# A product's copy between the halves of an exponential, combinations and turnings ahead of decode scores, and a norm's sum in two additions

**Profiler page.** How to read it: one execution, slowest core, us unless ns; L and a number is a source line. 1 busy time by engine, 2 the same in 40 slices (tenths; PEclk the granted TensorE clock), 3 DMA queues, 4 the chain that set the end, 5 groups by cost and what they waited for, 6 DMA issues and landing times.

```text
span 609.7 us, 11732 instructions; the slowest of 8 cores (604.2 to 609.7 us)
## 1 busy us (share of the span) xinstructions
PE 581.6 (95%) x4782; PEld 528.5 (87%) x4782; DVE 274.7 (45%) x693; ACT 198.6 (33%) x445; POOL 80.4 (13%) x106
## 2 busy tenths in 40 slices
PE   2999999999999999999999999999999899999995
PEld 2999998888788788888788788988899899999995
DVE  2783886522364325642465425744562722222002
ACT  4783245234225223323243323424344200001110
POOL 2020102121123322232222211000000000000000
PEclk9998999999999999999999999999999899999999
DMA  7997417533265848788463625249977478888980
GB/s 199 316 313 248 140 28 226 190 124 120 70 187 184 226 145 244 224 224 260 139 205 114 214 76 176 84 130 316 293 259 251 159 265 276 284 276 288 298 278 37
DMA packets 34869, 123.24 MB, mean 202 GB/s; under 512 B 5776, under 2 KB 9520, under 8 KB 31824
## 3 DMA queue, kind: packets, MB, share of 16 engines
q1 hardware_dynamic: 25056, 83.33, 42.2%
q0 software_dynamic: 9760, 39.16, 21.4%
HBM read 119.97 MB, written 7.96 MB: 210 GB/s over the span
## 4 chain that ended last, share of the span: by engine, by line
PE 82%; DVE 7%; DMA 3%; ACT 3%; issue 2%; SPq 1%; DVEq 0%; ACTq 0%
PE p_z L917 17%; PE p_z L897 15%; PE m_b L1772 13%; PE m_b L1785 7%; PE p_z L1016 5%; PE p_t L967 4%; PE p_z L887 4%; DMA p_kT<-w_sections 3%; PE p_scores L952 3%; PE m_b L1752 2%; PE p_z L1003 2%; PE p_z L984 2%; PE p_scores L944 2%; PE p_t L958 1%; DVE p_prob L1437 1%
## 5 line engine op out<-in xcount | busy, mean ns | idle before, releaser
L917 PE MATMUL p_z<-p_whi,h_hi 128*128 128x256 f32 x336 | 98.1, 292 | 0.7 <-ACT p_val L1191 0.5
L917 PE MATMUL p_z<-p_wlo,h_hi 128*128 128x256 f32 x336 | 94.2, 280 | 0.0
L917 PE MATMUL p_z<-p_whi,h_lo 128*128 128x256 f32 x336 | 94.2, 280 | 0.0
L1772 PE MATMUL m_b<-m_h,ring 128*128 128x136 f32 x672 | 79.8, 282 | 0.0
L1772 PEld LDWEIGHTS m_b<-m_h,ring 128*128 128x128 f32 x672 | 79.7, 193 | 0.0
L897 PE MATMUL p_z<-h_hi,p_whi 128*128 128x344 f32 (+1 forms) x224 | 73.6, 328 | 3.4 <-ACT p_kT L1171 2.4
L897 PE MATMUL p_z<-h_lo,p_whi 128*128 128x344 f32 (+1 forms) x224 | 71.1, 317 | 0.0
L897 PE MATMUL p_z<-h_hi,p_wlo 128*128 128x344 f32 (+1 forms) x224 | 71.1, 317 | 0.0
L917 PEld LDWEIGHTS p_z<-p_whi,h_hi 128*128 128x128 f32 x336 | 63.2, 188 | 8.9 <-ACT p_val L1191 4.8
L917 PEld LDWEIGHTS p_z<-p_wlo,h_hi 128*128 128x128 f32 x336 | 63.3, 188 | 0.0
L917 PEld LDWEIGHTS p_z<-p_whi,h_lo 128*128 128x128 f32 x336 | 63.3, 188 | 0.0
(11 more groups left out here) (295 smaller groups left out, 891.1 us busy)
## 6 DMA issues: line engine op xcount, KB each, us to landing
ring<-w_own SPq DMA_DIRECT2D x90, 512.0 KB, 5.1
p_raw<-w_sections SPq DMA_DIRECT2D x13, 1024.0 KB, 6.8
old_win_sample<-state_win POOLq DMA_DIRECT2D x8, 512.0 KB, 9.5
p_kT<-w_sections SPq DMA_DIRECT2D x3, 1024.0 KB, 15.4
p_pages<-xT SPq DMA_DIRECT2D x4, 516.0 KB, 14.7
p_prob<-w_sections SPq DMA_DIRECT2D x2, 1024.0 KB, 6.4
p_pages<-w_sections SPq DMA_DIRECT2D x2, 1024.0 KB, 8.3
p_raw<-w_own SPq DMA_DIRECT2D x4, 512.0 KB, 4.5
```

What stands on the lines that cost most here:

```text
L917: mm = nc.tensor.matmul(z[:, 0:CW], a[:, k, tok], b[:, k, :], start=(k == 0 and part_ == 0), stop=(k == KT - 1 and part_ == 2))
L1772: mm = nc.tensor.matmul(out, w[:, k * P:(k + 1) * P], h2[:, k, :], start=(k == 0), stop=(k == KT - 1))
```

**Timings so far.**

- time, median of 3 runs: 610.17 us
- profiled execution: its own time, its span: 611.43 us, 609.7 us
- TensorE busy: 581.6 us, 95%
- VectorE, ScalarE, GpSimd busy: 274.7, 198.6, 80.4 us
- chain that ended last: TensorE's share: 82%
- TensorE's wait at the start, for the first activations: 10.7 us
- its waits for the copy of a turning (L1205), for d_keep's copy (L1497), for values' copies (L1191): 1.2, 0.9, 0.5 us
- granted TensorE clock, mean of each core: 0.992 to 0.997

**Reference program.**

```python
h = rmsnorm(x)                       # then one projection to q, k, v of all branches and two gates
a = softmax(q1 k1) - lam * softmax(q2 k2)          # 8 "A" heads; prompt, and decode over 4096 cached keys
oa = rmsnorm(a @ v)
ob = combine_groups(dilated window attention)      # 4 "B" head slots
m = sigmoid(ga) * oa + sigmoid(gb) * (ob @ w_b_up)
x = x + rmsnorm(m @ w_out)
u = rmsnorm(x) @ w_gu
x = x + rmsnorm((silu(u[:, :F]) * u[:, F:]) @ w_down)
```

**Modification.** The list of steps goes through two more passes. `in_two` cuts the exponential of an A unit into two steps and puts the second behind the next `k` or `v` step, or, where none comes first, ahead of `combine`. `ahead_of_scores` moves a `combine` or `turn_a` that directly follows a `d_score` ahead of it, and of the decode score and value steps that stand directly ahead. In the second stage the sum of squares of the second norm is folded by two additions from eight tiles to two, the product with ones adds these two, and it stands behind the unit g = 3 and not behind g = 2.

```diff
+    def in_two(steps):
+        out, held = [], None
+        for step in steps:
+            if step[0] == "combine" and held:
+                out, held = out + [held], None
+            out.append(step)
+            if step[0] == "exp" and step[1] >= BH:
+                held = ("exp", step[1], 1)
+            if step[0] in ("k", "v") and held:
+                out, held = out + [held], None
+        assert held is None
+        return out
+
+    def ahead_of_scores(steps):
+        out = list(steps)
+        for kind in ("combine", "turn_a"):
+            for at in range(1, len(out)):
+                if out[at][0] == kind and out[at - 1][0] == "d_score":
+                    first = at - 1
+                    while first > 0 and out[first - 1][0] in ("d_values", "d_score"):
+                        first -= 1
+                    out[first:at + 1] = [out[at]] + out[first:at]
+        return out
...
-    return scaled_in_time(steps)
+    return scaled_in_time(ahead_of_scores(in_two(steps)))
...
-                        for c in range(2):
-                            nc.scalar.activation(prob[:, c * SEQ:(c + 1) * SEQ], prob[:, c * SEQ:(c + 1) * SEQ], ACT.Exp, scale=SCALE,
-                                                 bias=s[:, BIAS + c:BIAS + c + 1],
-                                                 accum_out=s[:, DEN + c:DEN + c + 1]).then_inc(s_p, 1)
+                        nc.scalar.activation(prob[:, i * SEQ:(i + 1) * SEQ], prob[:, i * SEQ:(i + 1) * SEQ], ACT.Exp, scale=SCALE,
+                                             bias=s[:, BIAS + i:BIAS + i + 1],
+                                             accum_out=s[:, DEN + i:DEN + i + 1]).then_inc(s_p, 1)
...
-                if g == 2:
-                    mean_of(1)
+                if g == 3:
+                    pe.wait_ge(s_tot, 2)
+                    for k in range(2):
+                        mm = nc.tensor.matmul(mean[:, 0:OWN], keep["ones"][:, :], sq[:, k, :], start=(k == 0), stop=(k == 1))
+                    mm.then_inc(s_mean, 1)
...
                 dve.wait_ge(s_sq, squares)
-                nc.vector.tensor_reduce(total[i][:, :], sq[:, :, :].rearrange("p k n -> p n k"), AX.X,
-                                        ALU.add).then_inc(s_tot, 1)
+                for half in (KT // 2, KT // 4):
+                    nc.vector.tensor_tensor(sq[:, 0:half, :], sq[:, 0:half, :], sq[:, half:2 * half, :], ALU.add)\
+                      .then_inc(s_fold if half > 2 else s_tot, 1)
+                    if half > 2:
+                        dve.wait_ge(s_fold, 1)
```

More of the change, by code:

```diff
@@ L1206, in _ @@
                 elif kind == "exp":
-                    if n == 0:
+                    if n == 0 and i == 0:
                         act.wait_ge(s_lam, 2)
@@ L1666, in merge_and_ffn @@
         s_part = sem("m_partial_total")
+        s_fold = sem("m_squares_folded")
         s_tot = sem("m_total")
@@ L1731, in mean_of @@
                 pe.wait_ge(s_tot, i + 1)
-                nc_sum = nc.tensor.matmul(mean[:, 0:OWN], keep["ones"][:, :], total[i][:, :], start=True, stop=(squares is None))
+                mm = nc.tensor.matmul(mean[:, 0:OWN], keep["ones"][:, :], total[i][:, :], start=True, stop=(squares is None))
                 if squares is not None:
                     pe.wait_ge(s_sq, squares)
-                    nc_sum = nc.tensor.matmul(mean[:, 0:OWN], keep["ones"][:, :], sq[:, KT - 1, :], start=False, stop=True)
-                nc_sum.then_inc(s_mean, 1)
+                    mm = nc.tensor.matmul(mean[:, 0:OWN], keep["ones"][:, :], sq[:, KT - 1, :], start=False, stop=True)
+                mm.then_inc(s_mean, 1)
             pe.wait_ge(*keep["own heads turned"])
```

**Outcome.** New time over old: 0.9898, so faster.

The kernel after takes 604.44 us (median), the one before 610.39 us in the same comparison; the ratio is 0.9898 with a 95% interval of 0.9879 to 0.9918, that is 6.2 us less (5.0 to 7.4) of 610.17 us. The forecast was 4.0 us less. Executions that were disturbed on one die are left out of all ratios here.

A forecast was written before the change was run, and what follows sets the result against it. The prediction took TensorE, busy for 581.6 of 609.7 us, to bound the kernel. Its terms summed as 2.4 + 0.8 - 0.6 + 1.45 = 4.05 us, so 610.2 - 4.0 = 606.2 us, range 604.2 to 608.9 us.

The forecast's parts named there:

- TensorE bounds: Whole kernel: TensorE is busy for 581.6 of 609.7 us, and the chain of waits runs through it for 82%.
- Only its idle time can be won: Whole kernel: the diff removes no product, so only TensorE's idle time can be won; 10.7 us of it lies ahead.
- The copy of a K product between the halves of the exponential wins 2.4 us: Attention units, ScalarE: with the K product's copy between the exponential's halves, three TensorE waits, 2.4 us in all, should go.
- the later second half would be covered by a whole further product: Attention units: second half and combination come a copy later, but the transposes needing them stand behind another whole product.
- Combinations and turnings ahead of decode scores win 0.8 us and lose 0.6: Local heads' turnings: 0.8 us back of a 1.1 us wait for a VectorE reciprocal, less 0.6 us for lost cover.
- loss of cover: Turnings moved ahead of decode products: each loses about 1 us of cover; 0.6 us set against the gain, an estimate.
- The second norm wins 1.45 us: Second norm: additions save 0.9 us, the mean's wait falls from 2.2 to 0.35 us; product and new waiting cost 0.2 each.
- the 0.2 us of new waiting: Second norm: 1.98 us from mean to first gating, with only 1.9 us of cover left, gives 0.2 us of waiting.
- The strongest way to the other side: Attention units: moved turnings meet unready combinations, about 1 us in each of six or more, giving 612 us; no chance given.

**Why the prediction was right in direction and too small.**

The main cause of the 6.2 us: TensorE, busy for 95% of the span, lost idle time in two places. From the first local score to the first product of `w_b_up` (the attention stretch) it took 2.3 to 3.1 us less. From the third unit of `w_gu` to the last (the `w_gu` stretch, in which the second norm's mean is taken) it took 2.3 us less on the two cores that had kept the full clock there, and 3.8 or 3.9 on the six that had a stretch at half clock behind the norm's wait of 2.2 us. The two together come to 6.2 us on the average of the cores. The norm's part alone measured 3.5 us less (0.9943), the two list passes alone 1.9 us less (0.9969).

The term that failed by most is the norm's: 1.45 us were forecast, and the stretch fell by 2.3 us and, with the clock that the sum left out, by 3.9.

- **TensorE bounds: right. Only its idle time can be won: not quite.** Most of the gain is waits that went. But the 672 matmul records of the `w_gu` stretch were busy for 79.8 us before and 78.2 after, so 1.6 us of busy time was won too, with no product removed: those records ran at a higher clock.
- **The copy of a K product between the halves of the exponential wins 2.4 us: the waits went, the net did not come.** The step that failed was that the later second half would be covered by a whole further product. In three units beside V products ScalarE stood 0.54 to 0.58 us for a V product before it could go on to the second half, and TensorE then waited 0.33 us each time for the combination, though a whole product stood between. With the halves alone the attention stretch fell by about 1.4 us, from 333.2 to 331.8 us. The forecast had 2.4.
- **Combinations and turnings ahead of decode scores win 0.8 us and lose 0.6: mis-sized low.** They were worth about 1.4 us: the wait of 1.1 us for a reciprocal went altogether, and one of 1.2 us for the copy of a turning, which the sum had left out, became two of 0.25 us. Before, that copy stood on ScalarE behind a decode exponential. That is 1.8 us of waits for 1.4 us of time; no wait shows the loss of cover that was forecast at 0.6 us, and where the 0.4 us went stays open. The 1.0 us of new waits for combinations is there with the halves alone. The two errors in the attention stretch nearly cancelled, which is luck: 2.6 us forecast, 2.3 to 3.1 us in the traces.
- **The second norm wins 1.45 us: mis-sized, it was 2.3 us before any clock.** The step that failed was the length of one unit. The forecast took 0.94 us; a unit is 16 matmul records and lasts 1.9 us, as the trace before shows it for the first two units (32 records in 3.94 us). A product one unit later therefore left no wait where 0.35 us was forecast, and two units of cover are 3.7 us and not 1.9, so the 0.2 us of new waiting did not come either. Moving the product behind the fourth unit and nothing else measured 3.2 us less and left 0.4 us of wait; the 0.9 us that the additions save mattered little behind that move. Alone, at the old place, the additions left a wait of 1.3 us and measured 1.7 us less.
- **The clock: left out of the sum.** The forecast priced a wait at its own length. The granted clock fell to 0.50 (1.2 GHz) after the 2.2 us wait on six of eight cores, and the `w_gu` stretch took 82.1 us there and 80.5 us where it stayed at 1.00 (2.4 GHz). With the wait filled by nine useless products the stretch took 80.5 us on all eight cores, and none of 72 readings of a core's mean clock fell to the 0.992 that 21 of 80 show for the kernel before, so here it was the idle time that lowered the clock; the time of that run (0.9988, 0.9971 to 1.0004) settles nothing by itself. The Trainium skill, TensorE: Matmul & The Clock Gate, Part 1, tells of a gate with two states, 1.2 and 2.4 GHz, set by how busy the engine has been; the windows here, at 0.50 and 1.00 with mixtures only where a change falls inside one, agree on the two levels.
- **The strongest way to the other side, 612 us by turnings that meet combinations not ready: did not come.** Waits of that kind came to 1.0 to 1.3 us by core.

What stays open: the parts measured alone sum to 5.4 us and not 6.2, which is within their intervals. Part of it may be the clock, which falls behind the 2.2 us wait only sometimes, so that the norm's part is worth 2.3 us on one core and 3.9 us on another. How often it falls in the executions without a profile is not settled, since a core's mean clock also holds an early fall near 50 us that the change does not touch; that one came on five of eight cores in the trace before and on two in the trace after.

**What to carry to other kernels.**

A wait of TensorE that is removed can be worth more than its length: look at the granted clock in the windows behind it, on every core, and price both. Before a product is moved by one step to hide a wait, take the step's length from two start times in the timeline and not from a count of matmuls in the source. When a long step of an engine that takes its list in order is cut to let another in between, ask when that other's input arrives: if it is not there yet, the second half waits for it, as here for 0.58 us.

**What the runs showed of the hardware.**

The fall of the clock behind one and the same wait is not certain. Behind 2.2 us of idle time at the second norm it fell on six, seven and one of eight cores in the traces of three kernels; with 1.3 us, 0.4 us or none there (the kernel after and four others, the one with the wait filled among them) on none of forty. The readings of a core's mean clock in all executions behind the ratios agree: a mean clock of 0.992 or less, which in the traces only cores with a fall at the norm and an early one show, came in 21 of 80 and 25 of 128 readings of the kernel before, in 17 of 56 with the two list passes alone, in 3 of 72 with the halves alone, and in none of 232 of the five kernels without that wait. Where it fell, the `w_gu` stretch was 1.5 to 1.7 us longer.

Idle time is not the only thing ahead of a fall. Near 50 us, about 1 us behind 12 products of two columns each that filled 2.0 us, the clock went to 0.50 on 24 of 64 cores in the eight traces, and on core 7 of the kernel before TensorE was busy for 2.00 of 2.00 us in the window ahead. So a busy row that is full is no sign that the clock will stay. No run changed those products, so that they are the cause is not shown.

A copy of a turning on ScalarE behind a decode exponential cost TensorE 1.2 us, though the copy itself lasts 0.6 us: the exponential waited for a maximum on VectorE, and that for the decode product. With the turnings side by side the wait was 0.25 us each.
